# An output projection moved from plain float32 products to three rounded passes, with the work around it put in another order

## What was changed

The output projection is now made of three passes. Its four weight parts are split like the others, and its input is kept only as two halves, in the place where the halves of the memory's norm lay: the attention part is split straight from PSUM by ScalarE and VectorE, the retention part by VectorE after its gain. Retention scores are taken from PSUM ahead of two subtractions and the scaling of the memory's keys; these keys are turned before the last memory chunk and not after it; the split of the query weight is spread out; and the second tile's norm of the cross attention is turned one chunk sooner. Semaphores that were freed for this are merged under other names (not shown), and some buffers lie elsewhere.

```diff
...
-        high_places = {"w_in": (16768, 18816, 22400, 24448), "w_cq": (11008, 13056, 15104, 17152),
-                       "w_co": (19200, 17152, 6912, 8960), "w_fin": (20480, 22528, 14336, 16384, 18432)}
-
-        KV_HIGHS = ((("const", CONST["pool"][0]), None), (("work", 24448), "w_in.3.1"), (("work", 17536), "w_in.4.1"),
-                    (("work", 19584), "w_in.4.1"), (("const", CONST["pool"][0]), "w_kv.0.1"),
-                    (("ring_w", 5 * SLOT), "w_kv.0.1"), (("ring_w", 0), "w_kv.0.1"), (("ring_w", SLOT), "w_kv.1.1"))
-
-        COUNT_FROM = {"w_in": 0, "w_kv": 20, "w_cq": 36, "w_co": 44, "w_fin": 52, "w_rk": 76,
-                      "a": 0, "m": 4, "b": 8, "d": 12, "f": 16}
-        HIGHS_FROM = {"w_in": 0, "w_kv": 10, "w_cq": 18, "w_co": 22, "w_fin": 26, "w_rk": 38}
+        high_places = {"w_in": (16768, 18816, 22400, 24448), "w_fin": (20480, 22528, 14336, 16384, 18432)}
...
+        HIGHS = {
+            "w_kv": ((("const", CONST["pool"][0]), None), (("work", 24448), "w_in.3.1"), (("work", 17536), "w_in.4.1"),
+                     (("work", 19584), "w_in.4.1"), (("const", CONST["pool"][0]), "w_kv.0.1"),
+                     (("ring_w", 5 * SLOT), "w_kv.0.1"), (("ring_w", 0), "w_kv.0.1"), (("ring_w", SLOT), "w_kv.1.1")),
+            "w_out": ((("work", 11904), "ro.1"), (("work", 13952), "ro.1"), (("work", 16000), "ro.1"),
+                      (("work", 18048), "ro.1")),
+            "w_cq": ((("work", 22400), "ckT.1.1"), (("work", 8960), "w_kv.3.1"), (("work", 13952), "w_out.0.1"),
+                     (("work", 16000), "w_out.1.1")),
+            "w_co": ((("work", 18048), "w_out.1.1"), (("work", 22400), "w_cq.0.1"), (("work", 6912), "cqT.1.1"),
+                     (("work", 20352), "cscore.1.1")),
+        }
+
+        COUNT_FROM = {"w_in": 0, "w_kv": 20, "w_out": 36, "w_cq": 44, "w_co": 52, "w_fin": 60, "w_rk": 84,
+                      "a": 0, "m": 4, "o": 8, "b": 10, "d": 14, "f": 18}
+        HIGHS_FROM = {"w_in": 0, "w_kv": 10, "w_out": 18, "w_cq": 22, "w_co": 26, "w_fin": 30, "w_rk": 42}
...
-        def part_low_dve(dve, name, n):
+        def part_low_dve(dve, name, n, halves=range(2)):
 
             c, k0 = parts_of(name)[n]
             whole = f"{name}.{c}.{k0}"
             dve.wait_ge(sem("w_high"), HIGHS_FROM[name] + n + 1)
             kt = views[whole][2]
-            for p_ in (slice(0, kt // 2), slice(kt // 2, kt)):
+            for half in halves:
+                p_ = slice(half * kt // 2, (half + 1) * kt // 2)
                 nc.vector.tensor_tensor(unit_view(whole, True)[:, p_], unit_view(whole)[:, p_],
                                         part_high(name, n)[:, p_].bitcast(F32), ALU.subtract).then_inc(sem("w_low"), 1)
...
-                    if k % 4 == 0:
-                        x_ready(t, k // 4)
+                    if k % step == 0:
+                        x_ready(t, k // step)
...
+            pe.wait_ge(sem("ck_scaled"), 1)
+            for t in range(T):
+                for half in range(2):
+                    transposed(pe, "D", f"ckT.{t}.{half}", memk, t, half)
             memory_chunks(3)
...
-            pe.wait_ge(sem("ck_scaled"), 1)
-            for t in range(T):
-                for half in range(2):
-                    transposed(pe, "D", f"ckT.{t}.{half}", memk, t, half)
-            await_moved(pe, "oT.1")
-            out_linear(pe, "w_out", mixT_a, lambda t: await_moved(pe, f"roT.{t}"), lambda: norm_pe(pe, "b", tiles=(0,)))
+
+
+            def mix_ready(t, pair):
+                if pair < 2:
+                    await_moved(pe, f"oT.{pair}")
+                else:
+                    pe.wait_ge(sem("x_low"), COUNT_FROM["o"] + t + 1)
+            for t in range(T):
+                for c in range(2):
+                    if t and c:
+                        norm_pe(pe, "b", tiles=(0,))
+                    rounded_chunk(pe, "w_out", c, t, "D", mix_ready, step=2)
...
                 copy_chunk_act(act, f"prT.{h}", prT[:, h])
+            for n in range(4):
+                part_high_act(act, "w_out", n)
+            peek(act, "w_kv.3.1")
             for hp in range(2):
-                copy_chunk_act(act, f"oT.{hp}", mixT_a[:, 2 * hp:2 * hp + 2])
+                ps = take(act, "A", f"oT.{hp}")
+                nc.scalar.copy(hT_high[:, 2 * hp:2 * hp + 2], ps[:, :].rearrange("p (k n) -> p k n", k=2)) \
+                    .then_inc(sem("o_high"), 1)
+            await_moved(act, "oT.1")
             kv_act(3)
             act.wait_ge(sem("ro_gated"), T)
-            for n in range(4) if "B" in phases else ():
-                part_high_act(act, "w_cq", n)
+            part_high_act(act, "w_cq", 0)
+            part_high_act(act, "w_cq", 1)
...
             part_low_dve(dve, "w_kv", 6)
-            part_low_dve(dve, "w_kv", 7)
-            dve.wait_ge(sem("rstd_ck"), 1)
-            scale_heads(memk, H, 200, range(T), sem("ck_scaled"))
             for h in range(H):
                 ps = take(dve, "D", f"rscore.{h}")
                 nc.vector.tensor_tensor(rsc[:, h], ps[:, 0:3 * P],
                                         C("decay")[:, h * 3 * P:(h + 1) * 3 * P], ALU.mult).then_inc(moved["D"], 1)
-
+            dve.wait_ge(sem("rstd_ck"), 1)
+            scale_heads(memk, H, 200, range(T), sem("ck_scaled"))
...
             nc.vector.tensor_copy(stat[:, 96:104], mv[:, :, 1]).then_inc(sem("ro_var"), 1)
+            part_low_dve(dve, "w_kv", 7)
+            headsT_dve(dve, "ckT", ckT, "cross_k_qk_g", range(T))
...
                                         proj[:, t, O["rg"]:O["rg"] + RW], ALU.mult).then_inc(sem("ro_gated"), 1)
-            for t in range(T):
+            part_low_dve(dve, "w_out", 0, halves=(0,))
+            peek(dve, "w_kv.3.1")
+            for hp in range(2):
+                ps = peek(dve, f"oT.{hp}")
+                dve.wait_ge(sem("o_high"), hp + 1)
+                nc.vector.tensor_tensor(hT_low[:, 2 * hp:2 * hp + 2], ps[:, :].rearrange("p (k n) -> p k n", k=2),
+                                        hT_high[:, 2 * hp:2 * hp + 2].bitcast(F32), ALU.subtract).then_inc(moved["A"], 1)
+            part_low_dve(dve, "w_out", 0, halves=(1,))
+            part_low_dve(dve, "w_out", 1)
+            for t in range(T):
+                h4, tok = slice(4, 8), slice(t * P, (t + 1) * P)
                 ps = take(dve, "D", f"roT.{t}")
-                nc.vector.tensor_tensor(mixT_a[:, 4:8, t * P:(t + 1) * P], ps[:, :].rearrange("p (k n) -> p k n", k=4),
+                nc.vector.tensor_tensor(hT[:, h4, tok], ps[:, :].rearrange("p (k n) -> p k n", k=4),
                                         bc(col("ret_gn_g", 4), P, 2), ALU.mult).then_inc(moved["D"], 1)
-            headsT_dve(dve, "ckT", ckT, "cross_k_qk_g", range(T))
-            for n in range(4) if "B" in phases else ():
-                part_low_dve(dve, "w_cq", n)
-            residual_dve(dve, "w_out", lambda: norm_split_dve(dve, "b", "cross_norm_g", 0))
+                await_moved(dve, f"roT.{t}")
+                L(nc.vector.tensor_copy(hT_high[:, h4, tok], hT[:, h4, tok]))
+                nc.vector.tensor_tensor(hT_low[:, h4, tok], hT[:, h4, tok], hT_high[:, h4, tok].bitcast(F32),
+                                        ALU.subtract).then_inc(sem("x_low"), 1)
+                if t == 0:
+                    part_low_dve(dve, "w_out", 2)
+                    part_low_dve(dve, "w_out", 3)
+            part_low_dve(dve, "w_cq", 0)
+            part_low_dve(dve, "w_cq", 1)
+            residual_dve(dve, "w_out", lambda: norm_split_dve(dve, "b", "cross_norm_g", 0),
+                         lambda: part_low_dve(dve, "w_cq", 2))
+            part_low_dve(dve, "w_cq", 3)
...
-        ckT = view(8960, KD, S)
+        ckT = view(20352, KD, S)
...
             rounded_linear(pe, "b", "w_cq", "AD", [(0, 0), (1, 0), (0, 1), (1, 1)],
-                           {(0, 1): lambda: norm_pe(pe, "b", tiles=(1,)), (1, 1): lambda: queries(0)})
+                           {(1, 0): lambda: norm_pe(pe, "b", tiles=(1,)), (1, 1): lambda: queries(0)})
...
         def cross_act(act):
-            norm_act(act, "b", X, ready=after_residual(act, "w_out"))
+            def ready(t):
+                if t:
+                    part_high_act(act, "w_cq", 2)
+                    part_high_act(act, "w_cq", 3)
+                await_moved(act, *residual_jobs("w_out", (t,)))
+            norm_act(act, "b", X, ready=ready)
...
```

More of the change, by code:

```diff
@@ L515, in part_high @@
             _, _, kt, w_ = views[f"{name}.{c}.{k0}"]
-            if name == "w_kv":
-                (base, at), _ = KV_HIGHS[n]
+            if name in HIGHS:
+                (base, at), _ = HIGHS[name][n]
                 return rounded(base, at, kt * w_).rearrange("p (k n) -> p k n", k=kt)
@@ L525, in part_high_act @@
             act.wait_ge(arrived[slots[0]], value)
-            if name == "w_kv":
-                if KV_HIGHS[n][1] is not None:
-                    peek(act, KV_HIGHS[n][1])
+            if name in HIGHS:
```

(29 more changed lines are left out.)

## The program it belongs to

```python
def retention_group(rq, rk, rv, rg, positions, gn_g):
    ...
    o = retention_chunkwise(q, k, v)
    mu = jnp.mean(o, axis=-1, keepdims=True)
    var = jnp.mean(jnp.square(o - mu), axis=-1, keepdims=True)
    o = ((o - mu) * lax.rsqrt(var + EPS)).reshape(B, S, RET_WIDTH) * gn_g.astype(jnp.float32)
    return (o * jax.nn.silu(rg.astype(jnp.float32))).astype(rq.dtype)

def memory_cross_attention(h, m, w_q, w_kv, q_qk_g, k_qk_g, w_o):
    q = rms_norm((h @ w_q).reshape(B, S, CROSS_HEADS, CROSS_HEAD_DIM), q_qk_g)
    kv = m @ w_kv
    k = rms_norm(kv[..., :D_MODEL].reshape(B, M, CROSS_HEADS, CROSS_HEAD_DIM), k_qk_g)
    v = kv[..., D_MODEL:].reshape(B, M, CROSS_HEADS, CROSS_HEAD_DIM)
    s = jnp.einsum('bshd,bmhd->bhsm', q, k, preferred_element_type=jnp.float32) * (CROSS_HEAD_DIM ** -0.5)
    p = jax.nn.softmax(s, axis=-1).astype(v.dtype)
    o = jnp.einsum('bhsm,bmhd->bshd', p, v).reshape(B, S, D_MODEL)
    return o @ w_o
```

## Baseline

| what | before |
|---|---|
| median of 3 runs (us) | 1249.56 |
| lowest and highest of them (us) | 1247.03, 2323.17 |
| the profiled execution's own time (us) | 1245.68 |
| its span in the profile (us) | 1243.9 |
| TensorE busy (us) | 1138.2 |
| VectorE busy (us) | 750.1 |
| ScalarE busy (us) | 302.1 |
| share of TensorE in the chain of waits | 80% |
| share of DMA waits in it | 8% |

### One profiled run, no edit

The page is one execution under the profiler, slowest core; times in us unless marked ns, Lnnn a source line. Parts: engine busy times, 40 slices in busy tenths (PEclk is TensorE's granted clock), DMA queues, the critical chain, the costliest instruction groups (busy, mean ns, idle before and its releaser), DMA issues.

```text
span 1243.9 us, 20204 instructions
## 1 busy us (share of the span) xinstructions
PE 1138.2 (92%) x8575; PEld 863.4 (69%) x8575; DVE 750.1 (60%) x1209; ACT 302.1 (24%) x515; POOL 96.1 (8%) x88
## 2 busy tenths in 40 slices
PE   6999999998785779999999999899998888999997
PEld 5878857865343334996588888677778764888886
DVE  5678755442120114665787787677866557878774
ACT  5556233310010004333200000325345312000000
POOL 2011000000000000020000000000110551000000
PEclk9999999999897889999999999999999999999999
DMA  9650356189999999433856650334300428655500
GB/s 345 231 203 34 130 203 243 60 320 412 420 420 419 421 420 380 160 144 110 296 169 203 197 174 36 102 135 153 114 2 4 139 94 273 211 190 174 178 1 34
DMA packets 106641, 247.36 MB, mean 199 GB/s; under 512 B 7169, under 2 KB 61456, under 8 KB 94130
## 3 DMA queue, kind: packets, MB, share of 16 engines
q1 hardware_dynamic: 106356, 245.84, 53.8%
q0 software_dynamic: 144, 0.15, 0.0%
q10 hardware_dynamic: 46, 0.01, 0.0%
HBM read 244.93 MB, written 1.05 MB: 198 GB/s over the span
## 4 chain that ended last, share of the span: by engine, by line
PE 80%; DMA 8%; DVE 6%; SPq 2%; issue 2%; ACT 1%; POOL 0%; DVEq 0%
PE bank L494 17%; PE bank L496 16%; PE bank L495 16%; DMA arena<-expert_w_gate 8%; PE bank L352 7%; PE bank L1455 4%; PE bank L1470 2%; PE bank L2583 2%; SPq L307 1%; PE bank L2564 1%; PE bank L1507 1%; PE bank L2455 1%; DVE ring_w_rounded L540 1%; PE bank L1898 1%; PE bank L450 1%
## 5 line engine op out<-in xcount | busy, mean ns | idle before, releaser
L494 PE MATMUL bank<-work_rounded,work_rounded 128*128 128x512 f32 (+2 forms) x792 | 310.9, 393 | 11.1 <-DVE work_rounded L1832 5.2
L496 PE MATMUL bank<-work_rounded,work_rounded 128*128 128x512 f32 (+2 forms) x792 | 305.4, 386 | 0.0
L495 PE MATMUL bank<-ring_w_rounded,work_rounded 128*128 128x512 f32 (+2 forms) x704 | 272.2, 387 | 0.0
L494 PEld LDWEIGHTS bank<-work_rounded,work_rounded 128*128 128x128 f32 x792 | 148.7, 188 | 40.9 <-issue 8.2
L496 PEld LDWEIGHTS bank<-work_rounded,work_rounded 128*128 128x128 f32 x792 | 148.7, 188 | 28.0
L495 PEld LDWEIGHTS bank<-ring_w_rounded,work_rounded 128*128 128x128 f32 x704 | 132.9, 189 | 23.8 <-issue 0.7
L1349 ACT ACTIVATE arena<-bank 128x256 f32<-128x256 f32 x52 | 20.0, 384 | 419.3 <-PE bank L496 336.5
L1455 PE MATMUL bank<-arena 128*32 128x256 f32 x896 | 71.2, 441 | 40.8 <-DMA arena<-expert_w_gate 34.5
L1832 DVE TENSOR_TENSOR ring_w_rounded<-arena,work_rounded 128x1024 fp32r<-128x1024 f32 x84 | 102.9, 1225 | 2.9
L1831 DVE CAST work_rounded<-arena 128x1024 fp32r<-128x1024 f32 (+1 forms) x140 | 93.8, 670 | 0.3
L1455 PEld LDWEIGHTS bank<-arena 128*32 128x32 f32 x896 | 37.4, 126 | 72.8 <-issue 61.2
(11 more groups left out here) (431 smaller groups left out, 1631.9 us busy)
## 6 DMA issues: line engine op xcount, KB each, us to landing
arena<-expert_w_up SPq DMA_DIRECT2D x29, 1024.0 KB, 21.6
arena<-expert_w_down SPq DMA_DIRECT2D x28, 1024.0 KB, 26.0
arena<-expert_w_gate SPq DMA_DIRECT2D x27, 1024.0 KB, 16.8
arena<-ffn_w_gate SPq DMA_DIRECT2D x22, 1024.0 KB, 5.4
arena<-ffn_w_up SPq DMA_DIRECT2D x22, 1024.0 KB, 7.9
arena<-ffn_w_down SPq DMA_DIRECT2D x22, 1024.0 KB, 4.9
arena<-hy_w_in SPq DMA_DIRECT2D x12, 856.0 KB, 13.1
arena<-w_in SPq DMA_DIRECT2D x8, 1024.0 KB, 13.5
```

Source lines behind the costliest of these rows:

```text
L494: nc.tensor.matmul(out, lhsT[0], rhs[0], start=first, stop=False)
L495: nc.tensor.matmul(out, lhsT[0], rhs[1], start=False, stop=False)
L496: return nc.tensor.matmul(out, lhsT[1], rhs[0], start=False, stop=last)
```

## Timing with the edit

The kernel needs nearly the same time, 0.34% less.

The changed kernel took 1242.46 us (median of 7 runs), the kernel before 1247.03 us in 7 runs beside it; the ratio is 0.9966, with a 95% interval of 0.9951 to 0.998, so between 2.5 and 6.1 us are gained. A later comparison on one chip, 12 runs against 23, gave 0.9973 (0.9962 to 0.9984), 2.0 to 4.7 us. (One run of each kernel, 2323.17 and 2922.69 us, was disturbed and is left out of the ratios.) The change is measurably faster, by about 0.3%.

The account below looks back on a forecast made before the run. TensorE was taken to bound the stretch from the memory chunks through the output projection. Projection 1.5 us plus second norm 1.5 us made 3 us, from about 1247.5 to 1244.5 us, range 1240 to 1249.5.

Parts of the forecast that it names:

- a 2 us wait filled: Second norm tile turned one chunk sooner: fills TensorE's 2 us wait before the next product, less some 0.5 us new waiting.
- The saving on TensorE: Output projection: 27.7 us of plain float32 products become 96 passes, about 22 us, so 5.6 us less TensorE work.
- VectorE takes it back: Projection's weight split: eight VectorE subtractions, 9.2 us, plus 1 us per token tile, mostly queued while the projection runs.
- The wait for the retention input: In the output projection, the first chunk was expected to wait some 3 us for the retention input.
- I leave the projection 1.5 us of its 5.6: Output projection: 1.5 us kept of 5.6 us TensorE saving, with the retention outputs' sooner start counted in.
- the sooner retention outputs: Scores evicted ahead of subtractions and key scaling: outputs start about 1.5 us sooner, spent by keys turned before the last memory chunk.
- the sum of 3 us: Whole block: 1.5 us from the projection plus 1.5 us from the second norm tile turned sooner.
- The strongest way to the other side: VectorE, waiting for the third query weight's half, delays residual and first norm 5 us or more; 1250 us; no separate chance.
- The last step: Expert stream, released at the end of this block: all of the 3 us gain carries through.

## Afterwards

### Why the prediction was right, and where it missed

Predicted were 1244.5 us and a gain of 3 us; measured were 1242.46 us, inside the range of 1240 to 1249.5, and a gain of 2.5 to 6.1 us. No gain at all would have lain in that range too, so the mechanism is judged by the changed block. The router's first matmul, which comes right after the block, started 2.59 us sooner (251.56 against 254.15 us).

The main cause of the gain is the second norm tile, turned one query chunk sooner, and not the projection. That one line in the kernel before moved the router's start from 254.15 to 252.25 us, 1.90 of the 2.59. The changed kernel without it started the router at 252.89 us, so all the rest brings 1.26 us by itself; the two parts overlap. With all the rest in place the line was worth 1.33 us, or 0.95 us against a second profile of the changed kernel (251.94). This ranking rests on the traces: timed, the line alone gave 1244.60 us and the rest without it 1244.34 us, 10 runs each. The prediction gave the line 1.5 us: a 2 us wait filled, less 0.5 of new waiting. The new waiting was 0.71 us in the changed kernel and none with the line alone. The direction held, and the price lies between the measured ones.

The saving on TensorE was sized too high: 5.6 us were forecast from 27.7 us of plain products against 96 passes of 0.23 us. From the projection's first product to the first of the query projection TensorE was busy 28.05 us before and 23.75 us in the changed kernel, the turning of the first norm included in both: 4.3 us less.

That VectorE takes it back was foreseen, and is shown: with the eight subtractions of the projection's weight left out, and as many passes on TensorE, the router started at 247.41 us, 4.15 us sooner, which is nearly all of the 4.3. The wait for the retention input was forecast as some 3 us and was 2.48. The Trainium skill, "VectorE: DVE Perf Modes", section "The TRN2 errata — SBUF-src ops pay a fixed extra latency per instruction", gives a float32 two-tensor operation (N + 151) / 0.96 ns; by that a subtraction over 1024 elements is an estimated 1.22 us. The trace agrees: the one that ran by itself is recorded with 1.22 us, and in a queue they follow each other every 1.14 us.

The step that was mis-sized is "I leave the projection 1.5 us of its 5.6", in which the sooner retention outputs were counted as well. The projection keeps nothing that can be seen: with plain products put back and all else changed, the router started 0.39 us later in one pair of profiles and 0.31 us sooner in another, and the times were 1243.46 against 1243.15 us, 12 runs each. What is left of that 1.5 comes from the new order: with it and plain products the router started 0.30 us and, in the second profile of that kernel, 0.62 us sooner than with the norm alone (252.25 against 251.95 and 251.63). So 0.3 to 0.7 us stand in place of 1.5, and the norm alone brought 1.9 in place of 1.5. That the sum of 3 us came near the block's 2.59 is in part luck, one term too large and the other too small.

The retention outputs themselves did start sooner, by 1.83 us where 1.5 were forecast (at 135.77 in place of 137.60 us), and the keys turned ahead of the memory chunk spent it: the transpositions after that chunk began at 151.22 against 151.32 us. The turning that no longer stands ahead of the projection let it begin at 152.98 in place of 154.05 us; from there to the query projection took 28.05 us before and 27.70 us now. The balance comes near the measured gain: the query projection starts 1.42 us sooner (180.68 against 182.10), the old wait of 1.63 us behind the second norm's turning goes and a new one of 0.71 us ahead of it comes, 2.3 of the 2.59 us. With plain products put back the query projection starts 1.18 us sooner (180.92), the old wait goes and one of 0.58 us comes: 2.2 us, as much as that kernel's router gained (251.95 against 254.15).

The strongest way to the other side was VectorE standing still for the third query weight's rounded half, which ScalarE makes; it was to hold back the first norm by 5 us or more and cost 1250 us. VectorE did stand still, for 5.10 us:

```profile
175.79 2.36 DVE L549 TENSOR_TENSOR ring_w_rounded<-arena,work_rounded 128x1024 fp32r<-128x1024 f32 x2 [5.10 <-ACT work_rounded L539]
```

Its split of the first norm ended at 182.32 us, 3.1 us later than in the kernel before (179.19), but the query projection began at 180.68 on the half that was ready; where a wait was seen there, in two other profiles of three-pass kernels, it was 0.43 and 0.32 us. From the standstill the chain that ended last goes on to the second norm's turning, where TensorE waited 0.71 us. The mechanism was real and the price, 5 us, was not. With plain products put back and all else changed, VectorE stood still there for 8.17 us, its split of the first norm ended at 182.30 us, and TensorE waited 0.58 us for the second norm. So the new order meets this limit with either projection, and no run took it away.

The last step, that the block's gain carries through the expert stream, held: the release of the stream moved by 2.59 us and the end of the expert stage by 2.61. The first comparison gave more (4.2 us), but the block's figure still lies in its interval, at the lower edge; it lies well inside that of the second, 2.0 to 4.7 us, and no run showed a gain elsewhere.

### What to carry to other kernels

Trading plain float32 products for three rounded passes made TensorE 4.3 us less busy here (28.05 to 23.75 us in the projection's stretch), but the split has to come from an engine that has the time: some 9 us of VectorE subtractions took 4.15 us of that back. Before such a trade, lay the splitting engine's queue beside the stretch and see when its last piece comes out. And look for a wait that a mere reordering fills: one norm's transposition set one chunk earlier brought 0.95 to 1.9 us here, and the rewriting of the projection nothing that can be seen.

### What the hardware showed that was not expected

After the 2.5 us wait TensorE came back at two different speeds in two executions of the same kernel. The windows of the whole change, timed again, after that wait (window, length, busy time and count by engine, then the granted clock, DMA share, GB/s):

```profile
158.80:160.40 1.60, 1.43 (x4) 1.17 (x5) 1.60 (x3) 0.82 (x1) 0.00 (x0) 0.50 1.05 392
160.40:162.00 1.60, 1.60 (x6) 1.27 (x5) 1.60 (x2) 1.08 (x1) 0.00 (x0) 0.55 1.05 387
```

The same windows of the first profile of that kernel:

```profile
158.80:160.40 1.60, 1.60 (x7) 1.34 (x8) 1.60 (x2) 1.12 (x1) 0.00 (x0) 1.00 1.05 388
160.40:162.00 1.60, 1.60 (x8) 1.30 (x8) 1.60 (x3) 0.79 (x1) 0.00 (x0) 1.00 1.06 388
```

A granted clock of 0.50 is the lower of the two levels, 1.2 and not 2.4 GHz; the passes there follow each other every 0.43 us in place of 0.23, and the first seven took 3.0 in place of 1.7 us. The wait before was the same in both, 2.49 and 2.48 us. The changed kernel with the second norm turned late, the same up to there, had the lower clock too after a wait of 2.50 us. The Trainium skill, "TensorE: Matmul & The Clock Gate", section "What's actually happening", says that the monitor behind the clock runs free and isn't started anew by a kernel, so that the point of the change moves from run to run; these profiles fit that, and no run here shows the monitor itself.

The slow passes cost little: the router started 0.38 us later than in the profile at full speed (251.94 against 251.56), of which 0.16 us lay in the start-up already. In the profile at full speed TensorE waited 1.37 us for the first norm, in the other no wait for it is recorded, and the norm's turning started at 174.02 and 174.23 us. A wait that VectorE and ScalarE set anyway hid most of the slow passes.
